# A gated recurrent and pooling layer on eight cores: the first tile's loads and statistics moved among the first modulation rows, the last normalisation moved to ScalarE and GpSimd, the second gate's rows summed later

## The diff under test

(In the diff, "..." also stands for the rest of `ada_done`, which is only indented anew.) The loads of `vecs`, `srow`, the first tile (`xs`) and the sixteen modulation rows (`ada`) get ranks that `first` turns into a fixed order, with the first tile's rows placed among the modulation rows; its statistics and normalisation get rank -12, ahead of the modulation sums at -11. `w_x` blocks 1 to 3 and their gate weights are gated on later rows. `NADA` becomes 24; the eight rows of gate 2 are summed from rank 6.5 on, `ada_done` is split in two, and `gtb1` gets another place. In the last normalisation all rows but 14 and 15 are scaled on ScalarE and multiplied on GpSimd. The planner's estimates of load times and its parameters and seeds change, and so the order of all engines.

```diff
--- before.py
+++ after.py
@@ -374,7 +374,11 @@
...
 
-    def order(self, tilt=10.0, rounds=1, shakes=(), hop=0.15, dma_gbps=0.28, keep=1, swap=8.0):
+    def first(self, rank_of):
+
+        return [-1e5 + 100 * s[5] if s[5] <= -9.5 else float(r) for s, r in zip(self.steps, rank_of)]
+
+    def order(self, tilt=10.0, rounds=1, shakes=(), hop=0.15, dma_gbps=0.30, keep=1, swap=8.0):
@@ -391,7 +395,7 @@
...
         for _ in range(rounds):
-            got = self.place(pre, list(rank_of), hop, dma_gbps, keep, swap)
+            got = self.place(pre, self.first(rank_of), hop, dma_gbps, keep, swap)
@@ -441,12 +445,12 @@
...
 K1 = 1024
-HOW = (2.0, 0, (2000001, 2000026, 2000034, 2000076, 2000106, 2000241))
+HOW = (5.0, 2, (5000001, 5000004, 5000032, 5000039, 5000056, 5000132, 5000171, 5000191, 5000322))
...
 DVE_PROD = True
-NADA = 28
+NADA = 24
@@ -547,7 +551,7 @@
...
         def load(key, out, in_, mb, rank, reads=(), sem=None, eng="sp", writes=()):
-            N.add(eng, dma_fn(out, in_), reads=reads, writes=[key] + list(writes), us=0.6 if eng == "pool" else 0.1, rank=rank, sem=sem or key, mb=mb)
+            N.add(eng, dma_fn(out, in_), reads=reads, writes=[key] + list(writes), us=0.78 if eng == "pool" else 0.4, rank=rank, sem=sem or key, mb=mb, lag=3.0)
@@ -582,10 +586,10 @@
...
 
-        load("vecs", vecs[:], vecs_d, 0.1, -9)
+        load("vecs", vecs[:], vecs_d, 0.1, -19.9)
         srow = at("srow", [P, D], F32, C0 + 2304)
-        load(reg("srow", C0 + 2304, 4 * K1), srow[:], rows_d[:, 0, :], 0.5, -9)
-        load("ident", ident[:], ident_d, 0.06, -9, eng="pool")
+        load(reg("srow", C0 + 2304, 4 * K1), srow[:], rows_d[:, 0, :], 0.5, -20)
+        load("ident", ident[:], ident_d, 0.06, -20, eng="pool")
@@ -600,9 +604,9 @@
...
         reg("junk0", MG + 24 * K1, 4 * K1)
-        act(junk0[:], srow[:], AF.Tanh, ["srow"], ["junk0"], 1.1, -9, table=TANH, scale=0.5)
-        dve("stt", ["junk0", "srow"], ["junk0"], 1.25, -9, out=junk0[:], in0=junk0[:], scalar=1.0, in1=srow[:], op0=ALU.add, op1=ALU.mult)
-        dve("ts", ["junk0"], ["srow"], 0.7, -9, out=srow[:], in0=junk0[:], scalar1=0.5, scalar2=None, op0=ALU.mult)
+        act(junk0[:], srow[:], AF.Tanh, ["srow"], ["junk0"], 1.1, -15, table=TANH, scale=0.5)
+        dve("stt", ["junk0", "srow"], ["junk0"], 1.25, -15, out=junk0[:], in0=junk0[:], scalar=1.0, in1=srow[:], op0=ALU.add, op1=ALU.mult)
+        dve("ts", ["junk0"], ["srow"], 0.7, -15, out=srow[:], in0=junk0[:], scalar1=0.5, scalar2=None, op0=ALU.mult)
@@ -638,8 +642,10 @@
...
                 t, k = xt[i], f"xt{i}"
-            load(k, t[:], xin[row:row + P, :], 0.5, -8.95 if row < 512 else rank - 0.5, reads=["wx.1"] if rank in (-0.45, -0.42) else [])
+            load(k, t[:], xin[row:row + P, :], 0.5, -19.55 + 0.3 * s if row < 512 else rank - 0.5, reads=["wx.1"] if rank in (-0.45, -0.42) else [])
             c = s
+            if row < 512:
+                rank = -12.0
@@ -672,11 +678,11 @@
...
             src = (1024 + j // 2 * P) if j % 2 == 0 else j // 2 * P
-            load(reg(f"ada{j}", D0 + j * 4 * K1, 4 * K1), ada[j][:], w_adaT[src:src + P, :], 0.5, -8 + j * 0.01)
+            load(reg(f"ada{j}", D0 + j * 4 * K1, 4 * K1), ada[j][:], w_adaT[src:src + P, :], 0.5, -19.8 + j * 0.1)
...
             mod = 1 if j % 2 == 0 else 0
-            ada_acc(mod * 8 + j // 2, ada[j][:], f"ada{j}", junk0[:], "junk0", -8)
+            ada_acc(mod * 8 + j // 2, ada[j][:], f"ada{j}", junk0[:], "junk0", -11)
@@ -693,7 +699,7 @@
...
         for b in range(4):
-            gk = ["acc11"] if b == 0 else ["acc5"]
+            gk = ["acc11"] if b == 0 else ["acc6"] if b == 1 else ["acc7"]
@@ -769,7 +775,7 @@
...
                     n_cast[0] += 1
-                    load(f"{nm}.{k}", out, in_, 0.65, rank, reads=[gate], sem=nm, eng="pool")
+                    load(f"{nm}.{k}", out, in_, 0.8, rank, reads=[gate], sem=nm, eng="pool")
@@ -937,27 +943,27 @@
...
 
-        def ada_done():
-            for (mod, bv, dst, dk) in ((3, V_BSH2, DV_SH2, "dvsh2"), (4, V_BSC2, DV_SC2, "dvsc2"), (2, V_BGT1, DV_G1, "dvg1"), (5, V_BGT2, DV_G2, "dvg2")):
-                dve("tt", acck(mod) + ["vecs"], [dk], 0.1, 6.8, out=DV(dst), in0=acc(mod), in1=V(bv), op=ALU.add)
-            dve("stt", ["dvsc2", "vecs"], ["dvgm2"], 0.1, 6.8, out=DV(DV_GM2), in0=DV(DV_SC2), scalar=1.0, in1=V(V_G2), op0=ALU.add, op1=ALU.mult)
-            dve("ts", ["dvg1"], ["dvg1"], 0.1, 6.8, out=DV(DV_G1), in0=DV(DV_G1), scalar1=0.5, scalar2=None, op0=ALU.mult)
-            for gi, gk, gv in ((0, "dvg1", DV_G1), (1, "dvg2", DV_G2)):
-                pool("copy", [gk], ["gsp0"], 0.3, 6.9, out=gsp[:, 0, :], in_=DV(gv))
...
+        def ada_done(gi, gk, gv, mods, r):
+            for (mod, bv, dst, dk) in mods:
+                dve("tt", acck(mod) + ["vecs"], [dk], 0.1, r, out=DV(dst), in0=acc(mod), in1=V(bv), op=ALU.add)
+            if gi == 0:
+                dve("stt", ["dvsc2", "vecs"], ["dvgm2"], 0.1, r, out=DV(DV_GM2), in0=DV(DV_SC2), scalar=1.0, in1=V(V_G2), op0=ALU.add, op1=ALU.mult)
+                dve("ts", ["dvg1"], ["dvg1"], 0.1, r, out=DV(DV_G1), in0=DV(DV_G1), scalar1=0.5, scalar2=None, op0=ALU.mult)
+            pool("copy", [gk], ["gsp0"], 0.3, r, out=gsp[:, 0, :], in_=DV(gv))
@@ -1040,16 +1046,18 @@
...
             if m == 0:
-                ada_late(32 - NADA, (C0 + 6400,), ("wTb3",), 4.2, 2.6 / max(32 - NADA, 1))
-                ada_done()
+                ada_late(24 - NADA, (C0 + 6400,), ("wTb3",), 4.2, 2.0 / max(24 - NADA, 1))
+                ada_done(0, "dvg1", DV_G1, ((3, V_BSH2, DV_SH2, "dvsh2"), (4, V_BSC2, DV_SC2, "dvsc2"), (2, V_BGT1, DV_G1, "dvg1")), 6.9)
+                ada_late(8, (C0 + 6400,), ("wTb3",), 6.5, 0.3)
+                ada_done(1, "dvg2", DV_G2, ((5, V_BGT2, DV_G2, "dvg2"),), 9.0)
...
 
-        gtb1 = at("gtb1", [P, D], F32, X1)
+        gtb1 = at("gtb1", [P, D], F32, E0 + 8 * K1)
         gtb2 = at("gtb2", [P, D], F32, X0)
-        load(reg("gtb1", X1, 4 * K1), gtb1[:], q_g[0].partition_broadcast(P), 0.5, 7.0, reads=["qg0"])
-        load(reg("gtb2", X0, 4 * K1), gtb2[:], q_g[1].partition_broadcast(P), 0.5, 7.5, reads=["qg1"])
+        load(reg("gtb1", E0 + 8 * K1, 4 * K1), gtb1[:], q_g[0].partition_broadcast(P), 0.5, 7.0, reads=["qg0"])
+        load(reg("gtb2", X0, 4 * K1), gtb2[:], q_g[1].partition_broadcast(P), 0.5, 9.5, reads=["qg1"])
@@ -1063,7 +1071,7 @@
...
                 n = 4 * m + s
-                N.add("sp", dma_fn(x1[n][:], xin[NTOK + n * P:NTOK + n * P + P, :]), writes=[f"x1_{n}"], us=0.1, rank=r - 0.5, sem=f"x1_{n}", mb=0.5, lag=XLAG)
+                N.add("sp", dma_fn(x1[n][:], xin[NTOK + n * P:NTOK + n * P + P, :]), writes=[f"x1_{n}"], us=0.4, rank=r - 0.5, sem=f"x1_{n}", mb=0.5, lag=XLAG)
@@ -1146,8 +1154,12 @@
...
                 rstd_of(stat[:, 24 + i:25 + i], stat[:, 28 + i:29 + i], stat[:, 32 + i:33 + i], f"f{i}", r)
-                dve("stt", [xk, f"rsf{i}", "fgb"], [xk], 1.25, r, port=True, out=x1[n][:], in0=x1[n][:], scalar=stat[:, 32 + i:33 + i], in1=fgb[:],
-                    op0=ALU.mult, op1=ALU.mult)
+                if n < 14:
+                    act(x1[n][:], x1[n][:], AF.Identity, [xk, f"rsf{i}"], [xk], 1.06, r, scale=stat[:, 32 + i:33 + i])
+                    pool("tt", [xk, "fgb"], [xk], 2.4, r, out=x1[n][:], in0=x1[n][:], in1=fgb[:], op=ALU.mult)
+                else:
+                    dve("stt", [xk, f"rsf{i}", "fgb"], [xk], 1.25, r, port=True, out=x1[n][:], in0=x1[n][:], scalar=stat[:, 32 + i:33 + i], in1=fgb[:],
+                        op0=ALU.mult, op1=ALU.mult)
...
```

More of the change, by code:

```diff
@@ new lines, in ada_done, with turn @@
+        def ada_done(gi, gk, gv, mods, r):
[5 more added lines that the diff above has]
+            pool("copy", [gk], ["gsp0"], 0.3, r, out=gsp[:, 0, :], in_=DV(gv))
+            pool("tt", [gk, "gsp0"], ["dvt0"], 0.3, r, out=DV(DV_T0), in0=DV(gv), in1=gsp[:, 0, :], op=ALU.subtract)
+            pool("copy", ["dvt0"], ["gsp1"], 0.3, r, out=gsp[:, 1, :], in_=DV(DV_T0))
+            pool("tt", ["dvt0", "gsp1"], ["dvt1"], 0.3, r, out=DV(DV_T1), in0=DV(DV_T0), in1=gsp[:, 1, :], op=ALU.subtract)
+            pool("copy", ["dvt1"], ["gsp2"], 0.3, r, out=gsp[:, 2, :], in_=DV(DV_T1))
+            tok = Bank(True)
+            def turn(e, tok=tok):
+                ins = None
+                for i in range(3):
+                    ins = e.matmul(ps[tok.bank][0:8, 0:P], lhsT=gsp[:, i, :], rhs=ident[:], start=(i == 0), stop=(i == 2))
+                return ins
+            N.add("pe", turn, reads=["gsp0", "gsp1", "gsp2", "ident"], writes=[tok], us=0.3, rank=r)
+            act(grow[:], lambda tok=tok: ps[tok.bank][0:8, 0:P], AF.Identity, [tok], ["grow"], 0.3, r)
+            N.add("sp", dma_fn(q_g[gi].rearrange("(c p) -> c p", p=P), grow[:]), reads=["grow"], writes=[f"qg{gi}"], us=0.1, rank=r, sem=f"qg{gi}", mb=0.01)
```

## What the kernel has to compute

```python
c_act = jax.nn.silu(c)
mod = c_act @ w_ada[l] + b_ada[l]                    # (B, 6D), D = 1024
sh1, sc1, gt1, sh2, sc2, gt2 = ...
h = rmsnorm(x, norm_mix_g[l]) * (1.0 + sc1) + sh1    # x: (4, 4096, 1024) float32
proj = h @ w_in[l]                                   # (B, S, 5D)
x_rnn, y_rnn, u_pool, g_a, g_b = jnp.split(proj, ...)
xr = causal_conv(x_rnn, conv_w[l], conv_b[l])
hr = rg_lru(xr, ...)                                 # two block gates, then a scan over the sequence
branch_a = (jax.nn.gelu(y_rnn) * hr) @ w_branch_a[l]
pooled = multiscale_pool(u_pool, w_pool[l], b_pool[l], pool_scale[l])
branch_b = pooled @ w_branch_b[l]
merged = jax.nn.sigmoid(g_a) * branch_a + jax.nn.sigmoid(g_b) * branch_b
x = x + gt1 * (merged @ w_out[l])
h = rmsnorm(x, norm_mlp_g[l]) * (1.0 + sc2) + sh2
x = x + gt2 * (jnp.square(jax.nn.relu(h @ w_up[l])) @ w_down[l])    # D_FF = 4D
return rmsnorm(x, final_g)
```

## The kernel as it stood

| what | value |
|---|---|
| median of 3 executions | 1220.09 us (1213.42 to 1380.47) |
| the profiled execution's own time | 1209.63 us |
| its span, slowest core (the cores: 1191.9 to 1208.1) | 1208.1 us |
| TensorE matmul busy | 1071.7 us (89%) |
| VectorE busy | 730.5 us (60%) |
| ScalarE busy | 687.1 us (57%) |
| GpSimd busy | 215.0 us (18%) |
| moved by DMA | 127.36 MB |

### Its profile

How to read it: one execution, slowest core, us unless ns; L and a number is a source line. 1 busy time by engine, 2 the same in 40 slices (tenths; PEclk the granted TensorE clock), 3 DMA queues, 4 the chain that set the end, 5 groups by cost and what they waited for, 6 DMA issues and landing times.

```text
span 1208.1 us, 17046 instructions; the slowest of 8 cores (1191.9 to 1208.1 us)
## 1 busy us (share of the span) xinstructions
PE 1071.7 (89%) x5262; PEld 495.0 (41%) x5262; DVE 730.5 (60%) x1074; ACT 687.1 (57%) x1054; POOL 215.0 (18%) x293
## 2 busy tenths in 40 slices
PE   0165899779999997999999999999999999999994
PEld 0132444334444443444444445444444444444441
DVE  3575589787545776899695865015643540317576
ACT  1268688789738876967896128951133226350352
POOL 0513315143302232232210112100000000000022
PEclk9987999989999999999999999999999999999997
DMA  9999658977554666243227473212001470000033
GB/s 275 224 186 212 180 143 205 193 130 201 88 136 95 98 142 149 36 97 44 61 91 223 140 190 72 36 25 46 1 1 23 76 112 1 0 1 1 18 127 135
DMA packets 46232, 127.36 MB, mean 105 GB/s; under 512 B 3888, under 2 KB 11456, under 8 KB 43840
## 3 DMA queue, kind: packets, MB, share of 16 engines
q1 hardware_dynamic: 21920, 90.82, 24.4%
q0 software_dynamic: 24224, 35.46, 22.2%
HBM read 144.93 MB, written 29.37 MB: 144 GB/s over the span
## 4 chain that ended last, share of the span: by engine, by line
PE 76%; DMA 7%; issue 5%; ACT 4%; DVE 4%; POOL 1%; SPq 0%; DVEq 0%; ACTq 0%; POOLq 0%
PE ps L579 75%; DMA wpl<-w_pl 3%; DMA ada<-w_adaT 1%; DMA w_ga<-q_wga 1%; DVE a L561 1%; DVE xr L561 1%; DMA xt<-xin 1%; ACT a L553 1%; ACT poolB L553 1%; PE ps L657 1%; PE ps L1084 0%; SPq L547 0%; PE ps L907 0%; ACT L553 0%; ACT thr L553 0%
## 5 line engine op out<-in xcount | busy, mean ns | idle before, releaser
L561 DVE TENSOR_TENSOR ps<-ps,gtb 128x512 f32<-128x512 f32 x160 | 111.3, 697 | 228.6 <-PE ps L579 228.3
L579 PE MATMUL ps<-h2T,wup 128*128 128x512 bf16 x1024 | 224.1, 379 | 0.7 <-ACT h2T L553 0.6
L579 PE MATMUL ps<-wdn,ff 128*128 128x512 bf16 x1024 | 223.0, 379 | 0.0
L553 ACT ACTIVATE ps<-ps 128x512 f32<-128x512 f32 x128 | 74.1, 585 | 219.9 <-PE ps L579 219.1
L561 DVE SCALAR_TENSOR_TENSOR xr<-ps,vecs,xr 128x511 f32<-128x511 f32 (+2 forms) x192 | 136.4, 741 | 39.3 <-ACT xr L553 33.6
L579 PEld LDWEIGHTS ps<-wdn,ff 128*128 128x128 bf16 x1024 | 99.9, 98 | 121.2 <-issue 2.1
L579 PEld LDWEIGHTS ps<-h2T,wup 128*128 128x128 bf16 x1024 | 99.8, 98 | 120.6 <-issue 1.3
L561 DVE TENSOR_TENSOR x<-ps,x 128x512 f32<-128x512 f32 x160 | 109.6, 690 | 14.1 <-DVE ps L561 1.2
L568 POOL TENSOR_TENSOR thi<-thi,a 128x1024 f32<-128x1024 f32 x32 | 77.5, 2424 | 200.9 <-ACT a L553 145.1
L553 ACT ACT_TABLE_LOAD x68 | 87.2, 1283 | 33.1 <-PE ps L579 22.8
L561 DVE TENSOR_TENSOR_SCAN a<-thr,hst,thi 128x512 f32<-128x512 f32 x64 | 81.3, 1301 | 18.0 <-POOL thi L568 17.8
(11 more groups left out here) (123 smaller groups left out, 1417.2 us busy)
## 6 DMA issues: line engine op xcount, KB each, us to landing
wTb<-w_adaT SPq DMA_DIRECT2D x32, 512.0 KB, 7.7
xt<-xin SPq DMA_DIRECT2D x29, 512.0 KB, 8.4
ada<-w_adaT SPq DMA_DIRECT2D x16, 512.0 KB, 16.9
x<-xin SPq DMA_DIRECT2D x16, 512.0 KB, 6.0
yout<-x SPq DMA_DIRECT2D x16, 512.0 KB, 2.7
wup<-w_up POOLq DMA_DIRECT2D x6, 1024.0 KB, 16.8
wdn<-w_dn POOLq DMA_DIRECT2D x6, 1024.0 KB, 14.3
q_h<-hTm SPq DMA_DIRECT2D x4, 1024.0 KB, 6.3
```

The costliest lines, as they stand in the source:

```text
L553: N.add("act", lambda e: e.activation(out=out() if callable(out) else out, in_=in_() if callable(in_) else in_, func=func, **kw), reads=re ...
L561: return m(**args)
L579: ins = e.matmul(ps[tok.bank][:, lo:hi], lhsT=l, rhs=r, start=(first and i == 0), stop=(last and i == n - 1))
```

## On the chip

Change in run time: -0.91%.

| | before | after |
|---|---|---|
| median of 6 executions | 1215.54 us | 1204.67 us |
| all of them | 1213.42 to 1380.47 | 1202.96 to 1242.58 |
| the profiled execution's own time | 1209.63 us | 1205.1 us |
| its span, slowest core | 1208.1 us | 1203.5 us |
| spans of all cores in it | 1191.9 to 1208.1 | 1196.5 to 1203.5 |

The changed kernel takes 0.9909 of the time before (95% interval 0.9881 to 0.9936): about 11 us, or 0.9%, faster. One execution of each kernel (1380.47 and 1242.58) was disturbed and is left out of the ratio.

The account below looks back on a forecast made before the run. TensorE was taken to bound the kernel, busy 1071.7 of 1208.1 us. The terms 5 + 2 - 1 were summed to about 6 to 8 us off 1220, predicting 1212 us, between 1195 and 1226.

Parts of the forecast that it names:

- the new order of everything else: All engines' order outside the named parts: counted as zero, give or take 8 us.
- the rows summed later: Eight modulation rows summed later free VectorE earlier, where TensorE is nearly full: 1 to 2 us gained.
- The start: Before the first projection: first tile loaded among modulation rows, projection near 47 us, 11 us earlier; about 5 us survive.
- the modulation sums as unmoved at 42 us: Kernel start: sums and normalised rows both ready near 42 us; transposes, shift and scale add about 4.5 us.
- the danger: Weight loads: same bytes cross the same DMA engines, the pooling weight's load stands behind loads gated on later rows.
- strongest way to a slower kernel: Later gates delay pooling and gate weights by 5 us, reordering adds TensorE-recurrence waits mid-kernel: about 1230 us; over 2% slower 0.04.
- The last normalisation: Kernel tail: moved to ScalarE and GpSimd, about 2.4 us a row under matmuls, last two on VectorE: 0 or 1 us lost.

## Looking back

### Why the prediction was right, and where its steps were wrong

The prediction said 1212 us, 6 to 8 us off, in a range of 1195 to 1226. Measured were 1204.67 us, 11 us off the 1215.54 us that six executions of the kernel before give (the 1220 of the prediction was the median of three). The direction was right and the time lay in the range, the sum behind it was not: its own terms give 5 to 7 us and not 6 to 8, and a gain and a loss larger than any of them were both missed. That what was left of them fell inside the range is luck.

**The main cause of the gain, of the parts that were tried alone, is the new order of the stages behind the start.** The prediction counted "the new order of everything else" as zero. That was the step that failed: the kernel before, put into the changed kernel's order from about 58 us on and otherwise left alone, took 1201.79 us, a ratio of 0.9929 (0.9902 to 0.9955), 8.6 us faster. In the traces TensorE's lost time (a stretch less its matmuls' columns at full clock) from 300 to 480 us fell by 8.6 us in that kernel and by 13.1 in the changed one. Before, TensorE stood 4.8 us (on the slowest core) for the gate weight of the merge with nothing else to run, and at ScalarE's evictions of the pooling branch; afterwards it has projections to do until the gate weight is there (453.0 us), and its waits for those evictions fell from 3.9 to 0.2 us. That the changed kernel loses 5 us less than that one from 210 to 300 and 4.5 us less from 300 to 480 us is not explained: its start, gates, SyncE queue and PSUM banks differ too, and these were not tried one by one. Nor do the parts add up. The 11 us are what is left of about 26 after a loss of 15 to one late load (below). Of the 26, 8.6 are the order, 1.7 the tail by the traces, and up to some 3 the rows summed later; the new start gave nothing. So about half is assigned to no part.

**The start.** The prediction had the first projection near 47 us and 5 us of the lead reach the end. Neither came. The first projection started at 52.06 instead of 58.36 us, 6.3 us earlier and not 11. The prediction took the modulation sums as unmoved at 42 us, and that was the wrong term: the first tile's 2 MB now come between the rows' 8 MB in the same stream, the last sum ends at 48.5 us, the shift and scale of the transposed tile wait for it, and the weight loads gated on it start later. The new start put alone into the kernel before made it 4 us slower (ratio 1.0035, 1.0020 to 1.0049), with the pooling weight landing at 89.6 instead of 87.1 us and the lead gone by 120 us. The old start put back into the changed kernel made that 7 us faster by the ratios to before (0.9850 against 0.9909; 1193.51 us). So the part that was to bring most of the gain took some of it away. The prediction had named the danger, the same bytes across the same DMA engines and gates on later rows, and priced it at less than the lead. The load that it feared for was not the one that suffered: in the changed kernel the pooling weight was issued at 50.71 us and landed 22.5 us later, at 73.2 us, which is 14 us earlier than before.

**A wait that nobody forecast.** The third gate block's load was issued last, at 58.3 us, behind four loads of 1 MB, and landed 81.6 us later. TensorE stood 16.5 us. With that load issued ahead of the four, the kernel took 1184.90 us (0.9784, 0.9762 to 0.9807, against 0.9909): the wait cost 15 us at the end. The prediction's strongest way to a slower kernel had the pooling and gate weights late by 5 us. The kind of cost was right and its size far too small; that the time still came out lower is due to gains that were missed as well, the order's first. Once that load is early the old start is no better than the new one (0.9795 against 0.9784): in the changed kernel the late sums hurt by holding back that last load. The Trainium skill, "DMA: Bandwidth & Descriptors", section "Two DMAs through the same engine are not ordered", says that descriptors within one queue of one DMA engine start in order. The trace agrees: the last of the four big loads was issued at 57.54 us and took 77.3 us to land, until 134.8 us, and the small block behind it landed at 139.9 us.

**The clock.** In the stretch with TensorE's wait (120 to 150 us) the mean granted clock was 0.68 of full speed, and 0.95 where the load came earlier. The Trainium skill, "TensorE: Matmul & The Clock Gate", section "What's actually happening", gives 1.2 GHz for an idle or cold array. The trace agrees in direction: the clock mean is lower where TensorE had stood.

**The rows summed later** were put at 1 to 2 us gained. With the four that the change had moved to a later stage summed early again, the changed kernel took 0.9935 of before instead of 0.9909, in overlapping intervals: that agrees with a gain of 1 to 2 us and does not show it.

**The last normalisation** was put at 0 to 1 us lost. It gained 1.7 us: the time from the last matmul to the end is 18.0 us on all eight cores before and 16.3 us on all eight after. One part of its price was read rightly: a row's multiplication took 2.36 us on GpSimd, under the matmuls. The tail of the changed kernel in its timeline:

```profile
1184.44 4.67 POOL L572 TENSOR_TENSOR x<-x,fgb 128x1024 f32<-128x1024 f32 x2
...
1187.38 0.70 DVE L565 TENSOR_TENSOR ps<-ps,gtb 128x512 f32<-128x512 f32 x1 [0.23 <-PE ps L583]
1188.18 0.69 DVE L565 TENSOR_TENSOR x<-ps,x 128x512 f32<-128x512 f32 x1
1189.02 1.06 ACT L557 ACTIVATE junk<-x 128x1024 bf16<-128x1024 f32 x1 [2.36 <-DVE x L565]
...
1192.21 1.28 DVE L565 SCALAR_TENSOR_TENSOR x<-x,stat,fgb 128x1024 f32<-128x1024 f32 x1 [0.59 <-POOL stat L572]
```

VectorE's last two operations of the last row's second half, the product with the gate and the add, end 1.5 us after they begin. Before, a row's normalisation of 1.27 us stood on VectorE between them (1191.54 us), so the last row was complete 3.3 us behind the last matmul instead of 1.6. No run had this part alone; that it made the difference is read from the traces, and every kernel with the old normalisation has 17.9 or 18.0 us there and every one with the new has 16.2 or 16.3.

### What to carry to other kernels

Before a load is moved forward, ask what it displaces in the same stream: here 2 MB moved ahead of gating rows brought the first projection 6 us forward and the last sum, on which weight loads were gated, 6.5 us back. In a queue that serves in order, small loads that are needed soon belong ahead of big ones that are needed late; one block of 128 KB in the wrong place cost 15 us. And where a planner orders everything, its new order is a change of its own: freeze the order and edit single queues to learn what each part is worth, as one part here, the new start, had the opposite sign of what the total suggested. And add the parts up: a total that comes out near the forecast says nothing of its terms.

### What was not expected of the hardware

A load of 128 KB took 81.6 us to land, with nothing wrong but its place: 4 MB of casts were issued just ahead of it in GpSimd's queue, while SyncE's loads shared the DMA engines (share 1.09 from 60 to 120 us, 203 GB/s). The same load issued 6 us earlier, at 52.45 us and ahead of these four, took at most 34.2 us.
